# Cross attention of a decoder step: where the samples' softmax, their transposes and the first head's outputs stand in each engine's order

## The chip, the core and the metric

The kernel runs on one core of one Trainium2 chip. The metric is the time of one execution in microseconds (us), lower is better. Three runs of the kernel before took 2050.84, 2054.99 and 2059.64 us, so their median is 2054.99 us. One more execution was profiled: it took 2050.99 us, and its trace has a span of 2049.0 us from the first to the last instruction.

## The reference, cut to what matters

One inference step of a two-layer decoder trunk for a prompt of 512 tokens and for 8 sample tokens that share every weight. Each layer has a mixer, a cross attention over 256 memory rows and a feed-forward part. The change lies in the cross attention, which runs once for each layer, with 4 heads of 256 features; the prompt has one memory, each sample a cache of its own:

```python
def cross_attn(h, mk, mv, w_xq, xq_norm, w_xo):
    q = rmsnorm((h @ w_xq).reshape(b, t, X_HEADS, X_HEAD), xq_norm)
    s = jnp.einsum('bthd,bmhd->bhtm', q, mk) * X_HEAD ** -0.5
    a = jax.nn.softmax(s, axis=-1)
    o = jnp.einsum('bhtm,bmhd->bthd', a, mv).reshape(b, t, D_MODEL)
    return o @ w_xo

xp = xp + cross_attn(rmsnorm(xp, norm_cross[i]), mk, mv, ...)
xs = xs + cross_attn(rmsnorm(xs, norm_cross[i]), cache_mem_k[i], cache_mem_v[i], ...)
```

## The kernel before

The order of the work is written out by hand. Each stage is a block with one instruction list for each engine, and semaphores are the only link between the lists. `attention(i, following)` (L2370) is the stage in question. It follows `out_memory_query(i)`, which makes the queries `q`, the prompt's keys `kv` and values `vm`, and which issues the loads of the samples' eight key caches; it is followed by the product with `w_xo` and the feed-forward part.

PSUM has eight banks. The prompt's scores of heads 0 and 2 go to banks 0 and 1, of heads 1 and 3 to banks 6 and 7. Transposes of the weights go to banks 2 and 3. `out_bank = (4, 0, 4, 6)` is the first of two banks for the outputs of each head. The samples' scores of all heads lie in bank 4.

- TensorE (PE): `scores(h)` (L2440) is 8 products of 128x128 by 128x256 for one head. `sample_scores(b0)` (L2453) multiplies the spread-out sample queries `one_query` with the cache of sample `b0`, in the order `KEY_ORDER = (7, 4, 5, 0, 1, 2, 3, 6)`; it waits for that cache's load. `transposes(h)` (L2471) turns the normalised weights of a head, `outputs(h)` (L2487) multiplies them with the values, in two halves `e` of 128 features with a bank each. `row_transposes(bank)` (L2481) turns the samples' weights `row`. `sample_values(b0)` (L2462) multiplies them with the value caches.
- ScalarE (ACT): `exp(h)` (L2542) in four pieces, the samples' exponent into `row` (L2569), `transposed(h)` (L2552) copies the turned weights out of PSUM, L2576 spreads the samples' turned weights over `one_weight`, `high(h)` (L2559) copies an output to `src_hi`.
- VectorE (DVE): `maxima(h)` (L2595), `normalised(h)` (L2602), the samples' maximum (L2622, L2623) and normalisation (L2626, L2627), `kept(h)` (L2609) for `src_lo`, and `split` (L562) of the next weights.
- GpSimd (POOL): zeroes `one_query` (L2425) and, once the last scores are there, `one_weight` (L2428), which lies where the prompt's keys lie.
- SyncE (SP): issues the load of the value cache of a sample once its key cache has been used (L2417), since the two share a place.

PE's list is scores(0), last_head_sums, scores(1), a wait for the spread queries, five sample scores, transposes(0), three sample scores, scores(2), transposes(1), scores(3), a wait for the normalised `row`, row_transposes(5), a wait for L2576, outputs(0), transposes(2), outputs(1), transposes(3), outputs(2), four sample values, outputs(3), four sample values. ACT's is exp(0), exp(1), transposed(0), exp(2), the samples' exponent, transposed(1), L2576, exp(3), high(0), transposed(2), and so on. DVE's is maxima(0), the copy of the sample queries into `one_query` (L2617), maxima(1), normalised(0), normalised(1), the samples' maximum, maxima(2), the samples' normalisation, maxima(3), normalised(2), kept(0), normalised(3), kept(1), and so on.

Of the kernel before, what the change touches and what calls it, by code (L numbers as in the profile page):

```python
# [21 lines left out]
ACT = mybir.ActivationFunctionType  # L22
# [312 lines left out]
class Kernel:  # L335
# [2034 lines left out]
    def attention(self, i, following):  # L2370
# [5 lines left out]
        nc = self.nc  # L2376
# [16 lines left out]
        def diagonal(t):  # L2393
            return t.rearrange("p (g x) -> p g x", g=KT)[:, :, 0:33 * B - 32:33]
# [7 lines left out]
        def by_head(bank, j):  # L2402
            return self.ps[:, bank, j * P:(j + 1) * P].rearrange("p (h x) -> p h x", x=32)[:, :, 0:B]
# [5 lines left out]
        with self.stage() as block:  # L2409
# [21 lines left out]
            def _(pe):  # L2431
# [52 lines left out]
                                                  self.const("ident"))  # L2484
                    ins.then_inc(self.sample_tensor.sem, 1)

                def outputs(h):  # L2487
                    pe.wait_ge(self.scalar_out.sem, self.scalar_out.at(h + 1))
                    if h % 2:
                        pe.wait_ge(self.exp_ready.sem, self.exp_ready.at(3 + h // 2))  # L2490
                    elif h:
                        pe.wait_ge(self.vector_out2.sem, self.vector_out2.at(h - 1))
                    for e in range(2):
                        for m in range(2):
                            ins = nc.tensor.matmul(self.ps[:, out_bank[h] + e, :], vm[:, m, (2 * h + e) * P:(2 * h + e + 1) * P],  # L2495
                                                   pt[h % 2][:, m], start=m == 0, stop=m == 1)
                    ins.then_inc(self.tensor_out2.sem, 1)

                scores(0)
                last_head_sums()  # L2500
# [6 lines left out]
                    sample_scores(b0)  # L2507
                scores(2)
                transposes(1)
                scores(3)  # L2510
                pe.wait_ge(self.sample_vector.sem, self.sample_vector.at(3))
                row_transposes(5)
                pe.wait_ge(self.sample_scalar.sem, self.sample_scalar.at(2))
                outputs(0)
                transposes(2)
                outputs(1)
                transposes(3)
# [22 lines left out]
            @block.scalar  # L2540
            def _(act):
                def exp(h):  # L2542
                    p = h % 2
                    act.wait_ge(self.maxima_ready.sem, self.maxima_ready.at(h + 1))
                    if h >= 2:
                        act.wait_ge(self.tensor_out.sem, self.tensor_out.at(h - 1))
                    for t in range(NC):
                        ins = nc.scalar.activation(pr[p][:, t], self.ps[:, score_bank[p] + t // 2, (t % 2) * MEM:(t % 2 + 1) * MEM],
                                                   ACT.Exp, bias=top[p][:, t:t + 1], scale=scale, accum_out=total[p][:, t:t + 1])
                        self.act.step(ins) if t < NC - 1 else self.act.tell(ins, self.exp_ready)  # L2550

                def transposed(h):  # L2552
                    act.wait_ge(self.tensor_out.sem, self.tensor_out.at(h + 1))
                    if h >= 2:
                        act.wait_ge(self.tensor_out2.sem, self.tensor_out2.at(h - 1))
                    self.act.tell(nc.scalar.activation(pt[h % 2].rearrange("p a b -> p (a b)"), self.banks(2, 2), ACT.Copy),
                                  self.scalar_out)

                def high(h):  # L2559
                    act.wait_ge(self.tensor_out2.sem, self.tensor_out2.at(h + 1))  # L2560
                    nc.scalar.activation(self.src[0][:, 2 * h:2 * h + 2, 0:T], self.ps[:, out_bank[h]:out_bank[h] + 2, :], ACT.Copy).then_inc(
                        self.source_hi.sem, 1)

                exp(0)
                exp(1)
                transposed(0)
                exp(2)
                act.wait_ge(self.sample_vector.sem, self.sample_vector.at(2))
                self.act.tell(nc.scalar.activation(row, self.ps[:, 4, 0:256], ACT.Exp, bias=stop, scale=scale,  # L2569
                                                   accum_out=stotal), self.sample_scalar)  # L2570
                transposed(1)
                act.wait_ge(self.pool_out.sem, self.pool_out.at(2))
                act.wait_ge(self.sample_tensor.sem, self.sample_tensor.at(1))
                for m in range(2):
                    own = diagonal(one_weight)[:, m * HP:(m + 1) * HP]
                    ins = nc.scalar.activation(own, by_head(5, m), ACT.Copy)  # L2576
                self.act.tell(ins, self.sample_scalar)
                exp(3)
                high(0)
                transposed(2)  # L2580
                high(1)
                transposed(3)
                high(2)
                high(3)
                act.wait_ge(self.values_used.sem, self.values_used.at(B))
                self.act.tell(nc.scalar.activation(row, self.ps[:, 0, 0:256], ACT.Copy), self.sample_scalar)
                act.wait_ge(self.sample_tensor.sem, self.sample_tensor.at(2))
                for j in range(2):
                    ins = nc.scalar.activation(sample_tiles(self.src[0], j), by_head(1, j), ACT.Copy)
                ins.then_inc(self.source_hi.sem, 1)  # L2590

            @block.vector
            def _(dve):
                self.after(dve, dve=1)
                def maxima(h):  # L2595
                    p = h % 2
                    dve.wait_ge(self.scores_ready.sem, self.scores_ready.at(h + 1))
                    self.dve.step(nc.vector.tensor_reduce(
                        top[p], self.banks(score_bank[p], 2).rearrange("p (t m) -> p t m", t=NC), AX.X, ALU.max))
                    self.dve.tell(nc.vector.tensor_scalar(top[p], top[p], -scale, None, ALU.mult), self.maxima_ready)  # L2600

                def normalised(h):  # L2602
                    p = h % 2
                    dve.wait_ge(self.exp_ready.sem, self.exp_ready.at(h + 1))
                    self.dve.step(nc.vector.reciprocal(total[p], total[p]))
                    self.dve.tell(nc.vector.tensor_tensor(pr[p], pr[p], total[p].unsqueeze(2).to_broadcast([P, NC, MEM]),
                                                          ALU.mult), self.vector_out)

                def kept(h):  # L2609
                    dve.wait_ge(self.source_hi.sem, his + h + 1)  # L2610
                    self.dve.tell(nc.vector.tensor_tensor(self.src[1][:, 2 * h:2 * h + 2, 0:T], self.ps[:, out_bank[h]:out_bank[h] + 2, :],
                                                          self.src[0][:, 2 * h:2 * h + 2, 0:T].bitcast(F32), ALU.subtract),
                                  self.vector_out2)

                maxima(0)
                dve.wait_ge(self.pool_out.sem, self.pool_out.at(1))
                self.dve.tell(nc.vector.tensor_copy(diagonal(one_query), q[:, :, T:N]), self.sample_vector)  # L2617
                maxima(1)
                normalised(0)
                normalised(1)  # L2620
                dve.wait_ge(self.keys_used.sem, self.keys_used.at(B))
                self.dve.step(nc.vector.tensor_reduce(stop, self.ps[:, 4, 0:256], AX.X, ALU.max))  # L2622
                self.dve.tell(nc.vector.tensor_scalar(stop, stop, -scale, None, ALU.mult), self.sample_vector)  # L2623
                maxima(2)
                dve.wait_ge(self.sample_scalar.sem, self.sample_scalar.at(1))
                self.dve.step(nc.vector.reciprocal(stotal, stotal))  # L2626
                self.dve.tell(nc.vector.tensor_scalar(row, row, stotal, None, ALU.mult), self.sample_vector)  # L2627
                maxima(3)
                normalised(2)
                kept(0)  # L2630
                normalised(3)
                kept(1)
                self.split(dve, following.at)
                kept(2)
                kept(3)
                self.split(dve, following.at + 1)
                dve.wait_ge(self.source_hi.sem, his + HP + 1)
                for j in range(2):
                    ins = nc.vector.tensor_tensor(sample_tiles(self.src[1], j), by_head(1, j),
                                                  sample_tiles(self.src[0], j).bitcast(F32), ALU.subtract)  # L2640
                self.dve.step(ins)
# [1200 lines left out]
```

## Time and profile before

| | before |
|---|---|
| median of 3 runs (lowest to highest) | 2054.99 us (2050.84 to 2059.64) |
| the profiled execution: its time, its span | 2050.99 us, 2049.0 us |
| PE busy | 1953.4 us (95%) |
| DVE, ACT, POOL busy | 1181.3, 488.0, 229.0 us |
| mean granted clock of TensorE | 0.978 of full speed |
| cross attention of layer 0 | about 550 to 605 us of the span |
| cross attention of layer 1 | about 1566 to 1618 us of the span |

The page gives shares over the whole span; they hide the attention stages, which take 5% of it. Such a stage is read from the chain of waits (what each step was released by, followed back from the end) and from the timeline of each engine, where a bracket behind a row is the idle time just before it and what ended it. Rows of a timeline join neighbouring instructions of the same line; the end of a matmul is modelled and overlaps the next by some 0.16 us, so starts are compared with starts. Times in rows are us from the start of the span, except "us to landing" of a transfer, which counts from its issue.

### The profile page before, as it was taken

The numbers are of one execution on the slowest core, as the hardware profiler recorded it, in microseconds if no ns is written. First come the engines' busy times: TensorE is split into PE (matmuls) and PEld (weight loads), VectorE is DVE, ScalarE is ACT, GpSimd is POOL, SyncE is SP. The second block draws the span as 40 slices with busy tenths as digits, with TensorE's granted clock in tenths as the row PEclk, the third lists the DMA queues.
The fourth block names the chain that finished last, engine by engine and source line by source line (L and its number), as shares of the span: only waits on it lengthen the run. The fifth ranks groups of instructions, "written<-read, shape, count | busy, mean of one in ns | idle before, by whom it ended". The sixth has DMA issues, their size and how long they took to land.

```text
span 2049.0 us, 39390 instructions
## 1 busy us (share of the span) xinstructions
PE 1953.4 (95%) x17453; PEld 1823.5 (89%) x17453; DVE 1181.3 (58%) x1476; ACT 488.0 (24%) x820; POOL 229.0 (11%) x215
## 2 busy tenths in 40 slices
PE   8999889989999999999999988888899999999999
PEld 8998768878969999999999975587888699999999
DVE  6885675477546555554467447554864565555532
ACT  2322543242232111110022045444322321111000
POOL 1210131022102000001110011031321010000000
PEclk9999998999999999999999999889999999999999
DMA  5222320025452222232222232302355422222321
GB/s 211 83 83 76 101 76 3 2 105 191 155 232 91 93 92 92 92 109 87 82 86 93 82 127 90 125 15 88 141 188 207 184 93 93 92 91 96 101 98 56
DMA packets 55278, 215.38 MB, mean 105 GB/s; under 512 B 6770, under 2 KB 9458, under 8 KB 48626
## 3 DMA queue, kind: packets, MB, share of 16 engines
q1 hardware_dynamic: 55154, 213.59, 30.4%
q8 instruction: 94, 1.54, 0.3%
q14 instruction: 30, 0.25, 0.0%
HBM read 198.07 MB, written 15.50 MB: 104 GB/s over the span
## 4 chain that ended last, share of the span: by engine, by line
PE 83%; DVE 9%; ACT 3%; issue 2%; DMA 1%; POOL 1%; SPq 0%; DVEq 0%; ACTq 0%; POOLq 0%
PE ps L602 62%; PE ps L304 2%; PE ps L889 2%; PE ps L2495 1%; PE ps L1935 1%; PE ps L1928 1%; DVE w_lo L575 1%; PE ps L1325 1%; PE ps L2884 1%; DMA h<-in_mem_k 1%; DVE mx_lo L675 1%; PE ps L2466 1%; DVE w_hi L573 1%; POOL spare L982 1%; PE ps L2132 1%
## 5 line engine op out<-in xcount | busy, mean ns | idle before, releaser
L602 PE MATMUL ps<-mx_hi,w_hi 128*128 128x260 f32 x2560 | 519.1, 284 | 8.5 <-DVE w_lo L575 7.5
L602 PE MATMUL ps<-mx_hi,w_lo 128*128 128x260 f32 x2560 | 516.4, 283 | 0.0
L602 PE MATMUL ps<-mx_lo,w_hi 128*128 128x260 f32 x2560 | 515.9, 283 | 0.0
L602 PEld LDWEIGHTS ps<-mx_hi,w_hi 128*128 128x128 f32 x2560 | 396.2, 189 | 10.7 <-DVE w_lo L575 7.5
L602 PEld LDWEIGHTS ps<-mx_hi,w_lo 128*128 128x128 f32 x2560 | 395.6, 189 | 0.0
L602 PEld LDWEIGHTS ps<-mx_lo,w_hi 128*128 128x128 f32 x2560 | 394.6, 189 | 0.0
L573 DVE CAST w_hi<-w 128x1024 fp32r<-128x1024 f32 (+1 forms) x240 | 181.9, 758 | 284.2 <-PE ps L602 274.5
L575 DVE TENSOR_TENSOR w_lo<-w,w_hi 128x1024 fp32r<-128x1024 f32 (+1 forms) x240 | 310.4, 1294 | 8.2
L602 PE MATMUL ps<-hid_hi,w_hi 128*128 128x260 f32 x704 | 141.8, 283 | 0.0
L602 PE MATMUL ps<-hid_hi,w_lo 128*128 128x260 f32 x704 | 141.7, 283 | 0.0
L602 PE MATMUL ps<-hid_lo,w_hi 128*128 128x260 f32 x704 | 141.3, 282 | 0.0
L706 DVE TENSOR_TENSOR spare<-ps,rstd 128x520 f32<-128x520 f32 x88 | 61.3, 696 | 136.6 <-PE ps L602 136.0
L681 POOL TENSOR_TENSOR spare<-spare,spare 128x520 f32<-128x520 f32 x35 | 67.1, 1918 | 534.0 <-ACT spare L669 533.8
L714 DVE TENSOR_TENSOR x<-x,ps 128x520 f32<-128x520 f32 x48 | 33.4, 696 | 136.9 <-PE ps L602 136.9
L602 PEld LDWEIGHTS ps<-hid_lo,w_hi 128*128 128x128 f32 x704 | 108.6, 188 | 0.0
L602 PEld LDWEIGHTS ps<-hid_hi,w_hi 128*128 128x128 f32 x704 | 108.4, 188 | 0.0
L602 PEld LDWEIGHTS ps<-hid_hi,w_lo 128*128 128x128 f32 x704 | 108.4, 188 | 0.0
L602 PE MATMUL ps<-src_hi,w_hi 128*128 128x260 f32 x464 | 95.7, 285 | 3.3 <-ACT src_hi L1181 3.3
L602 PE MATMUL ps<-src_lo,w_hi 128*128 128x260 f32 x464 | 95.5, 285 | 0.0
L602 PE MATMUL ps<-src_hi,w_lo 128*128 128x260 f32 x464 | 95.1, 284 | 0.0
L663 ACT ACTIVATE mx_hi<-x,par 128x520 fp32r<-128x520 f32 x48 | 34.8, 732 | 244.3 <-DVE x L714 240.2
L1122 ACT ACTIVATE spare<-spare 128x520 f32<-128x520 f32 x44 | 28.2, 641 | 268.4 <-DVE spare L706 268.4
(517 smaller groups left out, 2641.2 us busy)
## 6 DMA issues: line engine op xcount, KB each, us to landing
w<-in_w_gu SPq DMA_DIRECT2D x88, 512.0 KB, 3.6
w<-in_w_in SPq DMA_DIRECT2D x56, 512.0 KB, 3.7
w<-in_w_down SPq DMA_DIRECT2D x32, 704.0 KB, 4.0
w<-in_w_xkv SPq DMA_DIRECT2D x32, 512.0 KB, 3.7
scr<-in_mem_k SPq DMA_DIRECT2D x10, 1024.0 KB, 7.6
scr<-in_mem_v SPq DMA_DIRECT2D x10, 1024.0 KB, 19.8
w<-in_w_out SPq DMA_DIRECT2D x16, 512.0 KB, 6.8
w<-in_w_xq SPq DMA_DIRECT2D x16, 512.0 KB, 4.5
```

The source lines that it names most:

```text
L304: ins = k.nc.tensor.matmul(k.ps[:, bank, 0:MEM], self.raw[x][:, t], self.rows[:, t], start=t == 0, stop=t == KT - 1)
L573: nc.vector.tensor_copy(hi, raw).then_inc(self.weights_hi.sem, 1)
L575: nc.vector.tensor_tensor(lo, raw, hi.bitcast(F32), ALU.subtract).then_inc(self.weights_split.sem, 1)
L602: ins = nc.tensor.matmul(self.ps[:, 2 * (o % 2) + s, 0:b - a], w[:, k, :], v[:, x, a:b], start=first, stop=last)
L663: self.nc.scalar.activation(self.mx[0][:, o], self.x[:, o], ACT.Copy, scale=gain[:, o:o + 1]).then_inc(self.x_hi.sem, 1)
L675: self.nc.vector.scalar_tensor_tensor(self.mx[1][:, o], self.x[:, o], gain[:, o:o + 1], self.mx[0][:, o].bitcast(F32), ALU.mult, ALU.subtr ...
L681: eng.tensor_tensor(self.acc, self.sq[0] if o == 1 else self.acc, self.sq[o % 3], ALU.add).then_inc(self.x_summed.sem, 1)
L706: self.nc.vector.tensor_tensor(out, self.pair(2 * (o % 2)), self.rstd[:].rearrange("p (s n) -> p s n", s=2), ALU.mult).then_inc(self.produ ...
L714: self.nc.vector.tensor_tensor(x, x, self.pair(2 * (o % 2)), ALU.add).then_inc(self.product_read[o % 2].sem, 1)
L889: ins = nc.tensor.matmul(self.ps[:, 2 * (u // 4) + m, :], mem[:, x, lo_m:hi_m], w[:, k, :], start=x == 0 and n == 0, stop=x == KT - 1 and ...
L982: nc.gpsimd.tensor_tensor(self.mem_acc, self.mem_sq[:, 0] if k == 1 else self.mem_acc, self.mem_sq[:, k], ALU.add).then_inc(self.mem_summe ...
L1122: nc.scalar.activation(gate, gate, ACT.Silu).then_inc(self.silu_done.sem, 1)
```

## The change

It moves instructions in the lists of PE, ACT and DVE of the attention stage and removes or adds no arithmetic. On DVE the copy into `one_query` stands ahead of maxima(0), and the samples' normalisation ahead of maxima(2). On ACT the samples' exponent stands ahead of exp(2), and L2576 reads bank 4. On PE the row transposes stand ahead of scores(3) and write bank 4, out of which the samples' exponent has been read by then; the outputs of head 0 are issued half by half: the half in bank 5 behind scores(3), then the wait for L2576, then the half in bank 4.

```diff
-                def outputs(h):
+                def outputs(h, parts=(0, 1)):
                     pe.wait_ge(self.scalar_out.sem, self.scalar_out.at(h + 1))
...
-                    for e in range(2):
+                    for e in parts:
                         for m in range(2):
                             ins = nc.tensor.matmul(self.ps[:, out_bank[h] + e, :], vm[:, m, (2 * h + e) * P:(2 * h + e + 1) * P],
                                                    pt[h % 2][:, m], start=m == 0, stop=m == 1)
-                    ins.then_inc(self.tensor_out2.sem, 1)
+                    if 0 in parts:
+                        ins.then_inc(self.tensor_out2.sem, 1)
...
                 scores(2)
                 transposes(1)
+                pe.wait_ge(self.sample_vector.sem, self.sample_vector.at(3))
+                row_transposes(4)
                 scores(3)
-                pe.wait_ge(self.sample_vector.sem, self.sample_vector.at(3))
-                row_transposes(5)
+                outputs(0, (1,))
                 pe.wait_ge(self.sample_scalar.sem, self.sample_scalar.at(2))
-                outputs(0)
+                outputs(0, (0,))
                 transposes(2)
...
                 transposed(0)
-                exp(2)
                 act.wait_ge(self.sample_vector.sem, self.sample_vector.at(2))
                 self.act.tell(nc.scalar.activation(row, self.ps[:, 4, 0:256], ACT.Exp, bias=stop, scale=scale,
                                                    accum_out=stotal), self.sample_scalar)
+                exp(2)
                 transposed(1)
                 act.wait_ge(self.pool_out.sem, self.pool_out.at(2))
                 act.wait_ge(self.sample_tensor.sem, self.sample_tensor.at(1))
                 for m in range(2):
                     own = diagonal(one_weight)[:, m * HP:(m + 1) * HP]
-                    ins = nc.scalar.activation(own, by_head(5, m), ACT.Copy)
+                    ins = nc.scalar.activation(own, by_head(4, m), ACT.Copy)
                 self.act.tell(ins, self.sample_scalar)
                 exp(3)
...
-                maxima(0)
                 dve.wait_ge(self.pool_out.sem, self.pool_out.at(1))
                 self.dve.tell(nc.vector.tensor_copy(diagonal(one_query), q[:, :, T:N]), self.sample_vector)
+                maxima(0)
                 maxima(1)
...
-                maxima(2)
                 dve.wait_ge(self.sample_scalar.sem, self.sample_scalar.at(1))
                 self.dve.step(nc.vector.reciprocal(stotal, stotal))
                 self.dve.tell(nc.vector.tensor_scalar(row, row, stotal, None, ALU.mult), self.sample_vector)
+                maxima(2)
                 maxima(3)
```

## Rows read from the trace of the kernel before

**Rows 1.** The page, part 4: shares of the whole span's chain, by engine.
```profile
PE 83%; DVE 9%; ACT 3%; issue 2%; DMA 1%; POOL 1%; SPq 0%; DVEq 0%; ACTq 0%; POOLq 0%
```
**Rows 2.** The chain's shares by line between 700 and 1000 us.
```profile
by line: PE ps L602 100.1%
```
**Rows 3.** Chain of waits, layer 0, 545 to 612 us: start, length, what.
```profile
551.51 15.46 DMA h<-in_mem_k
...
576.61 1.56 DVE c L2627
...
585.32 3.44 PE ps L2495 x8
```
**Rows 4.** PE's timeline, layer 0: start, length, line, operation, count [idle before <- releaser].
```profile
559.24 1.07 PE L2457 MATMUL ps<-c,o 128*32 128x256 f32 x16 [1.19 <-DVE o L2617]
...
567.01 1.07 PE L2457 MATMUL ps<-h,o 128*32 128x256 f32 x16 [0.36 <-DMA h<-in_mem_k]
...
572.44 3.62 PE L2448 MATMUL ps<-c 128*128 128x256 f32 x16
578.22 0.44 PE L2483 MATMUL ps<-cst,c 128*128 128x128 f32 x2 [2.15 <-DVE c L2627]
579.14 5.31 PE L2495 MATMUL ps<-c 128*128 128x512 f32 x8 [0.48 <-ACT c L2576]
584.28 1.04 PE L2477 MATMUL ps<-cst,c 128*128 128x128 f32 x8
...
588.59 1.04 PE L2477 MATMUL ps<-cst,c 128*128 128x128 f32 x8
```
**Rows 5.** Windows of layer 0: busy PE, PEld, DVE, ACT, POOL; PEclk; DMA; GB/s.
```profile
576.10:579.10 3.00, 0.44 (x2) 0.20 (x2) 2.62 (x3) 1.55 (x5) 1.80 (x1) 0.98 1.00 421
579.10:582.60 3.50, 3.46 (x5) 1.53 (x6) 1.89 (x4) 2.26 (x8) 0.00 (x0) 0.53 1.02 428
```
**Rows 6.** PE's timeline, layer 1.
```profile
1582.19 1.05 PE L2457 MATMUL ps<-h,o 128*32 128x256 f32 x16
...
1587.60 3.62 PE L2448 MATMUL ps<-c 128*128 128x256 f32 x16
...
1594.29 3.70 PE L2495 MATMUL ps<-c 128*128 128x512 f32 x8 [0.48 <-ACT c L2576]
1597.83 1.04 PE L2477 MATMUL ps<-cst,c 128*128 128x128 f32 x8
...
1602.14 1.04 PE L2477 MATMUL ps<-cst,c 128*128 128x128 f32 x8
```
**Rows 7.** Timelines of DVE, ACT and POOL, layer 0, one engine after the other.
```profile
558.96 0.22 DVE L2617 COPY o<-c 128x64 f32<-128x64 f32 x1
...
568.68 0.15 DVE L2623 TENSOR_SCALAR c<-c 128x1 f32<-128x1 f32 x1
...
585.67 1.23 DVE L2611 TENSOR_TENSOR src_lo<-ps,src_hi 128x1024 fp32r<-128x1024 f32 x1 [4.57 <-ACT src_hi L2561]
...
587.14 1.22 DVE L2606 TENSOR_TENSOR c<-c 128x1024 f32<-128x1024 f32 x1
...
578.77 0.31 ACT L2576 ACTIVATE c<-ps 128x32 f32<-128x32 f32 x2 [1.40 <-PE ps L2483]
579.71 0.47 ACT L2548 ACTIVATE c<-ps,c 128x256 f32<-128x256 f32 x1 [0.62 <-ACT c L2576]
...
581.87 0.19 ACT L2548 ACTIVATION_READ_ACCUMULATOR c<-ps,c 128x1 f32 x1
584.54 1.02 ACT L2561 ACTIVATE src_hi<-ps 128x1024 fp32r<-128x1024 f32 x1 [2.48 <-PE ps L2495]
...
576.21 1.80 POOL L2428 MEMSET c<- 128x2048 f32 x1 [21.85 <-PE ps L2448]
```
**Rows 8.** The last key cache's load, layer 1: its issue, and KB and us to landing.
```profile
1567.19 0.45 SPq L2367 DMA_DIRECT2D h<-in_mem_k  x1
...
h<-in_mem_k SPq DMA_DIRECT2D x1, 1024.0 KB, 14.6
```

## Prediction, made before the changed kernel ran

> **What bounds the kernel now.** I read the page's chain first: 83% of the span is PE [rows 1], so a change is worth what it takes out of PE's order, and only where PE stands still. Behind the attention stage the chain is PE alone: between 700 and 1000 us it is the weight products and nothing else [rows 2]. So a microsecond saved in attention is not eaten by a later wait; it comes out at the end, once for each layer.
>
> Next I read the stage itself, in the chain of layer 0 [rows 3] and PE's timeline [rows 4]. The reader is to see four places where PE stands. (1) Ahead of the first sample scores it waits 1.19 us for DVE's copy L2617. (2) Ahead of the last sample scores it waits 0.36 us for key cache 6, whose load was issued at 551.51 and landed 15.46 us later [rows 3]. (3) Behind scores(3) it waits 2.15 us for the normalised `row` (L2627). (4) It waits 0.48 us more for L2576 ahead of outputs(0). Places 3 and 4 are the target. The clock adds to them: over the three us around them it is still granted 0.98, over the 3.5 us behind them 0.53 [rows 5], which is 1.2 GHz instead of 2.4. So outputs(0) takes 579.14 to 584.28, 5.14 us [rows 4], where layer 1, with the same 0.48 us wait ahead of it, takes 1594.29 to 1597.83, 3.54 us [rows 6].
>
> **The change, part by part.** I follow the start of transposes(3), which is the last place where something other than PE can come late: 588.59 us in layer 0 [rows 4], 1602.14 us in layer 1 [rows 6].
>
> The front. The copy ahead of maxima(0) removes wait 1, and delays maxima(0), exp(0) and normalised(0) by the copy's 0.22 us [rows 7]. Everything PE wins there it loses again at key cache 6: in layer 0 PE already waits for it, so the gain up to scores(2) is 0. In layer 1 that cache is issued at 1567.19 and lands 14.6 us later [rows 8], at 1581.79, and its scores start at 1582.19 [rows 6]: at most 0.40 us can be won. I take 0.35, nearest to that row because wait 1 is three times as long as what is needed.
>
> The samples' softmax. The samples' maximum is finished at 568.68 + 0.15 = 568.83 us [rows 7], some 8 us before L2627 starts at 576.61 [rows 3]. Today the exponent stands behind exp(2), which must first wait for scores(2) and maxima(2). Moved ahead, exponent and normalisation run while PE is busy with scores(2). Even if L2627 keeps its present 1.56 us [rows 3], `row` is there at about 571.3 (568.83, some 0.7 for the exponent as for a piece of exp, 0.2 for the reciprocal, 1.56: an estimate). PE wants it only behind transposes(1), where scores(3) starts today, at 572.44 [rows 4]. So this costs nothing; if the cover went, maxima(2) and exp(2) would be late by the excess. Wait 3 is gone.
>
> The row transposes ahead of scores(3). Two transposes of the kind of which eight take 584.45 to 585.32 us, 0.87 us (outputs(0) starts at 579.14 and lasts 5.31 [rows 4], outputs(1) starts at 585.32 [rows 3]): 0.22 us, now on PE's path ahead of scores(3). Scores(3) of layer 0 then ends at 572.44 + 3.62 + 0.22 = 576.28.
>
> What is late next. L2576 doesn't only need the turned `row`; it writes into `one_weight`, which POOL zeroes only after scores(3). That memset started 0.15 us behind scores(3) (576.06 to 576.21) and takes 1.80 us [rows 7]: so 576.43 to 578.23. This wait was hidden behind L2627 and becomes the one that ends last. ACT stands at it, and behind it on ACT are exp(3) and high(0). PE bridges most of it with the half of outputs(0) in bank 5: half of 3.54 us at full clock [rows 6], 1.77 us. With 0.05 us of handover (an estimate from 578.77 + 0.31 = 579.08 on ACT to 579.14 on PE [rows 4, 7]), L2576 runs 578.28 to 578.59, and the second half starts at 578.65, ends at 580.42. Then transposes(2), 0.87, and outputs(1), 3.44 [rows 3]: PE is ready for transposes(3) at 584.73.
>
> The other side of transposes(3) is ACT and DVE. Exp(3) follows L2576 at 578.64 and lasts 2.35 us (579.71 to 581.87 + 0.19 [rows 7]): to 580.99. High(0) starts at 581.04, kept(0) 1.13 us later (584.54 to 585.67), and normalised(3) is finished 2.69 us after that (585.67 to 587.14 + 1.22) [rows 7]: 584.86, handed over at 584.91. So transposes(3) goes from 588.59 to 584.91: 3.68 us, of which 5.14 - 3.54 = 1.60 is the clock. The new limit lies only 0.18 us behind PE.
>
> Layer 1 in the same way: scores(3) ends at 1587.60 - 0.35 + 0.22 + 3.62 = 1591.09 [rows 6], the memset at 1593.04, L2576 at 1593.40, exp(3) at 1595.80, normalised(3) at 1599.67, transposes(3) starts at 1599.72 instead of 1602.14: 2.42 us.
>
> The sum: 3.68 + 2.42 = **6.10 us**. Against the profiled execution's 2050.99 us that is 2044.9. The median of the runs shown is 4.00 us above the profiled one, so I predict 2054.99 - 6.10 = **2048.9 us**.
>
> The one price that the trace bounds badly is the clock. The rows show the same kind of gap followed by half speed in layer 0 and by full speed in layer 1. The Trainium skill (TensorE: Matmul & The Clock Gate, Part 1: The HAM clock gate) says that the activity monitor behind the clock runs on a schedule of its own that does not start with the kernel, so how many matmuls run slow varies from run to run. The two layers agree with it. By it, the 1.60 us of layer 0 would be part of the gain only in some runs, and the sum would lie between 4.5 and 6.1 us.
>
> **The rivals.**
>
> *The low clock stays, in another place.* PE still stands at key cache 6, now for about 1 us in layer 0 (0.36 before plus part of wait 1), and 0.65 us between the halves. If a stretch like that of layer 0 follows in layer 0, 1.60 us is lost: 2050.5. If in both layers, 3.2: 2052.1. For it: the 0.53 in layer 0 [rows 5]. Against it: no standstill of the new order is as long as the 2.15 + 0.48 us of today [rows 4]. Nothing excludes the other side either: if the typical run of before has low stretches in both layers, 1.6 us more is won: 2047.3.
>
> *The memset takes the place of the row wait entirely.* Its 1.80 us was measured beside L2627; beside maxima(3) it may be slower. If it took twice as long, 1.80 us a layer would be lost, since exp(3) and the second half both follow it: a gain of 2.5, 2052.5. For it: all depends on one POOL row [rows 7]. Against it: nothing in the new order runs on POOL beside it.
>
> *Slower: value loads get in the way of key cache 6.* The sample scores start 1.2 us earlier, each of them lets SP issue a 1 MB value load, and key cache 6 is still under way then. The transfers already run at 421 to 428 GB/s with a DMA share of 1 [rows 5], so each load that got ahead of it would delay it, scores(2) and all behind by some 2.5 us (1.05 MB by 421 GB/s). Slower than before begins where 6.1 / 2 = 3.05 us a layer are lost, or 1.2 loads ahead of it; with two a layer, 10 - 6.1 = 3.9 us is lost: 2058.9. For it: 14.6 and 15.46 us to landing [rows 3, 8] show a queue that is full. Against it: the value loads are issued later than key cache 6 in any case, in the same queue.
>
> *It does nothing.* If the samples' weights were not what outputs(0) waits for, the time would stay at 2055. The bracket behind L2483 names L2627 [rows 4], so this is weak.
>
> **How the numbers follow.** Forecast 0.62 (2048.9). Low clock in another place 0.17 (2050.5 to 2052.1), a clock that gives more than counted 0.07 (2047.3 or less), the memset 0.07 (2052.5), value loads ahead of the key cache 0.05 (2058.9), nothing 0.02. The range holds all but the value loads and the far tails. Three runs of one kernel lie 4.2 below to 4.7 above their median, so a median of a few runs can be off by some 3. From a gain of 2.5 to 8 and that scatter I get 2043 to 2056. A difference of 0.5%, 10.3 us, is about what a measurement of this kernel can tell from no change. The forecast of 6.1 us lies within it. Faster by more than that needs the clock's extra and a lucky median: 0.14. Slower by more than that needs over three loads a layer ahead of the key cache, or a stretch of low clock that no row of this stage shows: 0.03. That leaves 0.83.
>
> **What would show it.** Right: no wait for L2627 ahead of L2483; row transposes directly behind transposes(1); the memset's end, then L2576, then the second half of outputs(0) within 0.1 us each; PE waiting some 0.65 us there; key cache 6 ending a wait of about 1 us in layer 0, and scores(2) starting at 568.0 as before; transposes(3) waiting at most some 0.3 us for normalised(3), 3.5 us earlier in layer 0 and 2.4 in layer 1. Wrong: a later landing of key cache 6, a memset much longer than 1.80, a granted clock near 0.5 anywhere in the second half, or a gain inside attention that does not reach the end of the span.

## The result, and the profile after

The changed kernel took 2042.16 us (median of 5 runs, 2038.84 to 2044.92), beside 2054.99 us for the kernel before (5 runs, 2050.78 to 2059.64). The ratio is 0.9939, with a 95% interval of 0.9919 to 0.9958. That is 12.8 us, where 6.1 were forecast and 2043 to 2056 us were given as the range. The direction was right, the size was not.

The two profiled executions differ by less: 2050.99 and 2044.92 us, spans 2049.0 and 2042.9 us, 6.1 us apart. So these traces don't show 12.8 us. That their difference equals the forecast is chance: attention is 6.7 us shorter in the second and the rest of the span 0.6 us longer. Much of what follows is about the difference between one execution and many.

The changed kernel's page (span; part 1, busy us; part 2, granted clock in 40 slices):

```profile
span 2042.9 us, 39390 instructions
...
PE 1956.6 (96%) x17453; PEld 1826.6 (89%) x17453; DVE 1179.1 (58%) x1476; ACT 487.9 (24%) x820; POOL 229.0 (11%) x215
...
PEclk9999988999999999999999999799899999999999
```

PE's timeline of the changed kernel in layer 0, to be laid beside [rows 4]:

```profile
556.92 1.07 PE L2457 MATMUL ps<-c,o 128*32 128x256 f32 x16
...
562.10 1.09 PE L2477 MATMUL ps<-cst,c 128*128 128x128 f32 x8 [0.66 <-DVE c L2608]
...
565.10 1.07 PE L2457 MATMUL ps<-h,o 128*32 128x256 f32 x16
566.10 3.72 PE L2448 MATMUL ps<-c 128*128 128x256 f32 x16
...
570.53 0.38 PE L2483 MATMUL ps<-cst,c 128*128 128x128 f32 x2
570.75 3.62 PE L2448 MATMUL ps<-c 128*128 128x256 f32 x16
574.20 1.88 PE L2495 MATMUL ps<-c 128*128 128x512 f32 x4
576.77 1.98 PE L2495 MATMUL ps<-c 128*128 128x512 f32 x4 [0.69 <-ACT c L2578]
578.59 1.04 PE L2477 MATMUL ps<-cst,c 128*128 128x128 f32 x8
...
583.02 1.09 PE L2477 MATMUL ps<-cst,c 128*128 128x128 f32 x8
```

The waits of 1.19 and 2.15 us are gone. In their place stand 0.66 us for normalised(0) (L2608) and 0.69 us for L2576, which has moved to L2578. The row transposes (L2483) follow transposes(1) at once. In layer 1 the part from scores(2) on is the same to 0.01 us:

```profile
1579.08 3.72 PE L2448 MATMUL ps<-c 128*128 128x256 f32 x16
...
1589.75 1.99 PE L2495 MATMUL ps<-c 128*128 128x512 f32 x4 [0.69 <-ACT c L2578]
...
1596.00 1.09 PE L2477 MATMUL ps<-cst,c 128*128 128x128 f32 x8
```

What ends the 0.69 us is read on the other engines (timelines of DVE, ACT and POOL, layer 0, beside [rows 7]):

```profile
567.88 0.35 DVE L2628 TENSOR_SCALAR c<-c 128x256 f32<-128x256 f32 x1
...
575.73 0.61 DVE L2602 TENSOR_SCALAR c<-c 128x4 f32<-128x4 f32 x1
...
576.40 0.31 ACT L2578 ACTIVATE c<-ps 128x32 f32<-128x32 f32 x2 [1.54 <-POOL c L2428]
...
574.52 1.81 POOL L2428 MEMSET c<- 128x2048 f32 x1 [21.22 <-PE ps L2448]
```

ACT now waits 1.54 us for POOL's memset, which in its turn starts when scores(3) is done. And the granted clock stays full over the place where layer 0 had 0.53 before [rows 5] (windows of the changed kernel; busy PE, PEld, DVE, ACT, POOL, then clock, DMA share, GB/s):

```profile
576.00:579.10 3.10, 2.41 (x10) 1.33 (x10) 1.75 (x3) 2.57 (x10) 0.32 (x1) 1.00 1.00 423
```

### The profile page after: what moved, and what is told of

Its sections match the earlier page's. It is cut to its first block, busy times and chain, and to the rows that moved or that the text cites. A ratio compares the mean times of both kernels' runs of the same rounds, so it can differ in the third digit from the quotient of the medians.

```text
span 2042.9 us, 39390 instructions
## 1 busy us (share of the span) xinstructions
PE 1956.6 (96%) x17453; PEld 1826.6 (89%) x17453; DVE 1179.1 (58%) x1476; ACT 487.9 (24%) x820; POOL 229.0 (11%) x215
## 3 DMA queue, kind: packets, MB, share of 16 engines
q8 instruction: 94, 1.54, 0.3%
## 4 chain that ended last, share of the span: by engine, by line
PE 84%; DVE 9%; ACT 3%; issue 2%; POOL 1%; DMA 1%; SPq 0%; DVEq 0%; ACTq 0%; POOLq 0%
PE ps L602 63%; PE ps L304 2%; PE ps L889 2%; PE ps L2495 1%; PE ps L1928 1%; PE ps L1935 1%; PE ps L2448 1%; DVE w_lo L575 1%; PE ps L1325 1%; PE ps L2466 1%; DVE mx_lo L675 1%; DVE w_hi L573 1%; POOL spare L982 1%; PE ps L2132 1%; DVE scr L2728 1%
```

## The experiments

Two lengths are compared in all traces. "Attention" is the time on PE's timeline from the first product of scores(0) (L2448) to the first product with `w_xo` (L633), in each layer. "outputs(0)" is put down as at half speed where its row shows it (4.9 us or more instead of 3.7). "Cache 6" is the time from issue to landing of the load of key cache 6.

| kernel | attention, layer 0 / 1 (us) | outputs(0) at half speed in | cache 6, layer 0 / 1 (us) |
|---|---|---|---|
| before | 54.47 / 52.29 | layer 0 | 15.5 / 14.6 |
| e7_before_b (before again) | 53.02 / 54.81 | layer 1 | 15.6 / 15.8 |
| e8_before_c (before again) | 53.99 / 54.62 | both | 14.7 / 15.7 |
| changed | 50.02 / 49.99 | none | 14.6 / 14.6 |
| e1_again (changed again) | 50.01 / 49.90 | none | 14.6 / 14.6 |
| e9_after_c (changed again) | 50.26 / 49.84 | none | 14.9 / 14.4 |
| e2_front | 53.78 / 51.92 | layer 0 | 15.0 / 14.6 |
| e3_back | 51.33 / 50.39 | none | 16.0 / 15.0 |
| e4_fill | 52.87 / 52.29 | none | 15.4 / 14.6 |
| e5_whole | 53.48 / 51.88 | layer 0 | 14.9 / 15.0 |
| e6_early_zero | 49.47 / 49.29 | none | 14.9 / 14.7 |
| e10_early_b | 49.31 / 49.04 | none | 14.7 / 14.5 |
| e11_swap | 49.76 / 49.85 | none | 14.6 / 14.8 |
| e12_early_swap | 48.88 / 49.10 | none | 14.7 / 14.9 |

**The changed kernel again (e1_again), no edit.** The question was the size.

> The changed kernel once more, for its size and a second trace. Theory A (the attention rows of the two profiled executions carry the gain, 4.5 us in layer 0 and 2.4 in layer 1, and what the medians show beyond that is chance of the clock in the mixers): 6 to 8 us faster than before, a ratio of about 0.9965. Theory B (the typical execution of before loses more in attention than its profiled one did, or the change acts on later stages): about 12 us faster again, a ratio of about 0.994.

Measured: 2045.53 us (9 runs) beside 2052.22 us for before (32 runs), ratio 0.9961 (0.9947 to 0.9975). Theory A's size, 6.7 us; its attention is that of the first trace to 0.1 us. Theory B's 12 us did not come again.

**Only the copy (e2_front).**

```diff
-                maxima(0)
                 dve.wait_ge(self.pool_out.sem, self.pool_out.at(1))
                 self.dve.tell(nc.vector.tensor_copy(diagonal(one_query), q[:, :, T:N]), self.sample_vector)
+                maxima(0)
                 maxima(1)
```

> Before, with the copy into one_query ahead of maxima(0) and nothing else. Theory A: 0.3 to 1.2 us faster, since PE loses again at key cache 6, or at normalised(0), what it wins at the first wait. Theory B: several us, if key cache 6 lands later in most executions of before than in the profiled one.

Measured: 2049.69 us (12 runs) beside 2052.22, ratio 0.9981 (0.9969 to 0.9993): 1.4 to 6.4 us faster, above the 0.3 to 1.2 us of theory A. Its attention is only 0.69 and 0.37 us shorter than in the first trace of before, but 2.0 us shorter in the two layers than in the mean of the three traces of before; 1.2 us of that lie between the starts of scores(1) and scores(2), where the copy acts, and the rest is the clock, low in one of its two stages. PE's timeline in layer 0 shows where the copy's gain ends, at normalised(0) (L2606) and at cache 6:

```profile
555.70 1.07 PE L2457 MATMUL ps<-c,o 128*32 128x256 f32 x16
...
560.89 1.09 PE L2477 MATMUL ps<-cst,c 128*128 128x128 f32 x8 [0.67 <-DVE c L2606]
...
564.27 1.07 PE L2457 MATMUL ps<-h,o 128*32 128x256 f32 x16 [0.42 <-DMA h<-in_mem_k]
```

**All but the copy (e3_back).** The changed kernel with these lines turned back:

```diff
+                maxima(0)
                 dve.wait_ge(self.pool_out.sem, self.pool_out.at(1))
                 self.dve.tell(nc.vector.tensor_copy(diagonal(one_query), q[:, :, T:N]), self.sample_vector)
-                maxima(0)
```

> The changed kernel with the copy into one_query left behind maxima(0). Theory A: 4.5 to 6 us faster than before. Theory B, clock form: 10 us or more, since the long wait behind scores(3) is gone here too and with it the low clock of most executions.

Measured: 2045.84 us (12 runs), ratio 0.9961 (0.9946 to 0.9975), 6.4 us faster by the medians, between the two theories. In its trace, attention is 1.3 and 0.4 us longer than in the changed kernel: wait 1 is back and cache 6 landed 16.0 us after its issue in layer 0, so that PE waited for it:

```profile
561.48 1.07 PE L2457 MATMUL ps<-c,o 128*32 128x256 f32 x16 [1.19 <-DVE o L2619]
...
569.72 1.07 PE L2457 MATMUL ps<-h,o 128*32 128x256 f32 x16 [0.83 <-DMA h<-in_mem_k]
```

**The wait filled (e4_fill).** Before, with PE kept at work in wait 3:

```diff
                 scores(3)
+                for _ in range(8):
+                    nc.tensor.matmul(self.ps[:, 5, 0:P], self.const("ones"), self.const("ident"), start=True, stop=True)
                 pe.wait_ge(self.sample_vector.sem, self.sample_vector.at(3))
                 row_transposes(5)
```

> Before, with eight products of two constant 128x128 tiles on PE (into bank 5, which is overwritten behind them) in the wait for the samples' row, some 1.8 us of work where PE stands still for 2.15; the path stays as it was. It leaves only the effect on the clock. Theory A: 0 to 1.6 us faster (layer 0's half-speed stretch goes in those executions that have it). Theory B, clock form: 4 to 6 us faster, since the wait lets the clock fall in both layers of most executions.

Measured: 2051.08 us (12 runs) beside 2052.22, ratio 0.9993 (0.9977 to 1.0008). That is 1.1 us, theory A's size, and by its interval anything from 1.6 us slower to 4.7 us faster. PE's timeline, layer 0:

```profile
573.63 1.95 PE L2512 MATMUL ps<-cst 128*128 128x128 f32 x16
575.94 0.44 PE L2483 MATMUL ps<-cst,c 128*128 128x128 f32 x2 [0.37 <-DVE c L2629]
576.87 3.70 PE L2495 MATMUL ps<-c 128*128 128x512 f32 x8 [0.48 <-ACT c L2578]
580.40 1.04 PE L2477 MATMUL ps<-cst,c 128*128 128x128 f32 x8
```

The row transposes still wait for DVE, and the path is as long as before; but outputs(0) takes 576.87 to 580.40, 3.53 us, against 5.14 in layer 0 of before [rows 4]. Attention of layer 0 is 1.60 us shorter than in the first trace of before, of layer 1 the same. That is the price of the low clock, taken alone. That the filling prevents the low clock is not shown: it rests on two stages of one trace, and 2 of the 6 stages of before ran at full clock without it.

**The outputs whole (e5_whole).** The changed kernel without the two halves:

```diff
-                outputs(0, (1,))
                 pe.wait_ge(self.sample_scalar.sem, self.sample_scalar.at(2))
-                outputs(0, (0,))
+                outputs(0)
```

> The changed kernel with the outputs of head 0 issued whole behind the wait for L2576. The row transposes and the samples' softmax stay ahead. If the half in bank 5 covers the wait for the memset, as both theories of the changed kernel's trace have it, PE stands about 2.4 us behind scores(3) again, and transposes(3) comes some 1.6 us later in each layer than in the changed kernel: attention 3.2 us longer in the two layers, 3.4 us shorter than before at the same clock; up to 1.6 us more in a layer where the clock falls in that gap. If the half changes nothing (ACT and DVE set transposes(3) anyway), attention stays as in the changed kernel.

Measured: 2049.59 us (12 runs) beside 2052.17 (29 runs), ratio 0.9990 (0.9979 to 1.0001). The gap is back; PE's timeline in layer 0 and in layer 1:

```profile
576.54 5.40 PE L2495 MATMUL ps<-c 128*128 128x512 f32 x8 [2.40 <-ACT c L2577]
...
1581.72 3.72 PE L2448 MATMUL ps<-c 128*128 128x256 f32 x16
...
1592.39 3.70 PE L2495 MATMUL ps<-c 128*128 128x512 f32 x8 [2.40 <-ACT c L2577]
...
1600.24 1.04 PE L2477 MATMUL ps<-cst,c 128*128 128x128 f32 x8
```

Its windows over the same places, clock in the third column from the right:

```profile
576.50:580.00 3.50, 3.46 (x5) 1.44 (x6) 1.08 (x1) 2.26 (x8) 0.00 (x0) 0.55 1.01 426
1592.30:1595.80 3.50, 3.41 (x8) 1.58 (x9) 1.14 (x1) 2.30 (x9) 0.00 (x0) 1.00 1.03 433
```

The same 2.40 us gap was followed by a clock of 0.55 in one layer and of 1.00 in the other. In layer 1, without a low stretch, attention is 51.88 us, 1.9 longer than in the changed kernel. In before, scores(2) of layer 1 starts at 1583.17:

```profile
1583.17 3.72 PE L2448 MATMUL ps<-c 128*128 128x256 f32 x16
```

From scores(2) to transposes(3) e5_whole takes 1600.24 - 1581.72 = 18.52 us there, before 1602.14 [rows 6] - 1583.17 = 18.97 and the changed kernel 16.92, all at full clock. So of 2.05 us a layer the half in bank 5 carries 1.60, the size expected, and softmax and transposes ahead alone only 0.45: they put the wait for the memset in the place of the wait for `row`. Beside before at the same clock the two layers are only 1.9 us shorter, not the 3.4 expected.

**Before, two more traces (e7_before_b, e8_before_c), no edit.**

> The kernel before once more, for a second trace of it. Theory A (scatter lies in the mixers, attention costs the same but for one low stretch): attention of layer 0 takes 52.9 us without a low stretch or 54.5 with one, layer 1 52.3. Theory B (its typical execution loses more in attention): over 54 us in both layers.

> The kernel before, for a third trace, read in the same way: theory A wants 52.9 or 54.5 us in layer 0 and 52.3 in layer 1, theory B more than 54 us in both.

Measured: 2050.71 and 2051.74 us (8 runs each). Neither theory fits. The three traces of before have outputs(0) at half speed in layer 0, in layer 1, and in both. PE's timeline of e7_before_b, layers 0 and 1:

```profile
578.15 3.70 PE L2495 MATMUL ps<-c 128*128 128x512 f32 x8 [0.48 <-ACT c L2576]
...
1592.06 5.40 PE L2495 MATMUL ps<-c 128*128 128x512 f32 x8 [0.48 <-ACT c L2576]
```

And of e8_before_c, layers 0 and 1:

```profile
574.75 5.40 PE L2495 MATMUL ps<-c 128*128 128x512 f32 x8 [0.48 <-ACT c L2576]
...
1589.08 5.31 PE L2495 MATMUL ps<-c 128*128 128x512 f32 x8 [0.48 <-ACT c L2576]
```

That is 4 stages of 6 at half speed, where the forecast counted 1 of 2. Over all kernels with a gap of more than 2 us there (before three times, e2_front, e5_whole) it is 6 of 10 stages, over the nine traces without it (with e4_fill, where it is filled) none of 18. Attention is 107.7 us in the mean of three traces of before (both layers together), 100.0 in the mean of three of the changed kernel: 7.7 us, of which 2.2 is the clock ((1.60 + 1.69 + 1.70 + 1.60) / 3, each as outputs(0)'s length less 3.54).

**The zeroes early (e6_early_zero, e10_early_b).** The changed kernel with `one_weight` in two free places, zeroed right behind `one_query`:

```diff
-        one_weight = self.flat(self.X_KV)[:, 0:KT * B * 32]
+        one_weight = [self.cut(2048 * 5, 4 * B * 32).rearrange("p (g x) -> p g x", g=4), self.w[:, :, KT * P:KT * P + 256]]
...
-                pool.wait_ge(self.stored.sem, self.stored.count)
-                pool.wait_ge(self.scores_ready.sem, self.scores_ready.at(HP))
-                self.pool.tell(nc.gpsimd.memset(one_weight, 0.0), self.pool_out)
+                self.pool.step(nc.gpsimd.memset(one_weight[0], 0.0))
+                self.pool.tell(nc.gpsimd.memset(one_weight[1], 0.0), self.pool_out)
...
```

> The changed kernel with one_weight in two places that are free during attention, so that POOL zeroes it right behind one_query and not after scores(3). If the memset is the new limit: L2576 directly behind transposed(1), no wait between the halves of outputs(0), maxima(3)'s small L2602 back at 0.17 us from 0.61, exp(3) and transposes(3) about 0.78 us earlier in each layer, attention 1.5 us shorter in the two layers than in the changed kernel. If it is not (maxima(3) or PE would come last anyway): no difference over 0.3 us a layer.

> one_weight zeroed early, in two free places, beside the changed kernel on one chip. From its trace, 0.65 us a layer less in attention: 1.3 us faster than the changed kernel, 8.5 to 9 faster than before.

Measured: 2042.39 us (6 runs) beside 2052.17, ratio 0.9952 (0.9937 to 0.9968); again 2042.51 us (6 runs) beside 2051.80 (12 runs), 0.9954 (0.9938 to 0.9969). In e6's PE timeline outputs(0) runs in one piece, behind no wait:

```profile
574.83 3.60 PE L2494 MATMUL ps<-c 128*128 128x512 f32 x8
...
579.14 3.60 PE L2494 MATMUL ps<-c 128*128 128x512 f32 x8
582.88 1.09 PE L2476 MATMUL ps<-cst,c 128*128 128x128 f32 x8
```

On DVE the small operation of maxima(3), now L2601, is back at 0.17 us:

```profile
576.36 0.17 DVE L2601 TENSOR_SCALAR c<-c 128x4 f32<-128x4 f32 x1
```

Attention is 0.6 to 0.9 us shorter in each layer than in the changed kernel, near the 0.65 to 0.78 expected. The memset was the new limit.

**The changed kernel a third time (e9_after_c), no edit.**

> The changed kernel beside the next three on the same chip, and a third trace of it. Theory A' (attention is 5.2 us shorter at full clock, and outputs(0) runs at half speed in more than half of the attention stages of before and in none of the changed kernel): 50.0 us of attention in both layers, no low stretch in either, 7 to 8 us faster than before. Theory C (the 12.8 us of the first five runs are the true size): 11 us or more faster.

Measured: 2042.98 us (7 runs) beside 2051.80 (12 runs), ratio 0.9960 (0.9945 to 0.9975), 8.8 us by the medians, 5.1 to 11.3 by the interval: theory A' within it, theory C at its edge. Its trace has no low stretch.

**normalised(3) ahead of kept(0) (e11_swap, and with the early zeroes e12_early_swap).**

```diff
                 normalised(2)
-                kept(0)
                 normalised(3)
+                kept(0)
                 kept(1)
```

> The changed kernel with normalised(3) ahead of kept(0) on DVE, which takes high(0) and kept(0) out of what transposes(3) waits for. In the changed kernel's trace PE is ready at 582.90 and transposes(3) starts at 583.02: 0.1 us a layer, not to be told from it by time; the bracket for L2608 ahead of transposes(3) should be gone. If something else holds transposes(3), it stays.

> Both: one_weight zeroed early and normalised(3) ahead of kept(0). With the zeroes early, PE is ready for transposes(3) at 582.58 and starts it at 582.88, so 0.3 us a layer more than the early zeroes alone: attention 49.1 us in layer 0 and 49.0 in layer 1, about 2 us faster than the changed kernel.

Measured: 2042.58 us, ratio 0.9954 (0.9936 to 0.9972), and 2041.47 us, 0.9948 (0.9930 to 0.9967), 6 runs each beside 2051.80. PE's timeline of e11_swap has transposes(3) directly behind outputs(1), 3.43 us after its start, where the changed kernel needs 3.56 (579.46 to 583.02):

```profile
578.03 3.60 PE L2495 MATMUL ps<-c 128*128 128x512 f32 x8
581.46 1.04 PE L2477 MATMUL ps<-cst,c 128*128 128x128 f32 x8
```

So DVE did hold transposes(3), by 0.1 us, as forecast. Both edits together take attention to 98.0 us in the two layers, 2.0 less than the changed kernel. By time the four kernels of that comparison (2042.98, 2042.51, 2042.58, 2041.47) can't be told apart; the shorter attention is shown in the traces alone.

## Why the prediction was wrong in size and in its front, and right behind scores(2)

**The sum beside the rows.** The forecast's 6.10 us has three terms: the front 0.35, the low clock 1.60, and the order behind scores(2) 4.15 (3.68 - 1.60 and 2.42 - 0.35). In the mean of three traces of each kernel attention gives 1.5, 2.2 and 4.0, together 7.7 us. So the front was short by 1.2 us and the clock by 0.6, and behind scores(2) 0.2 less came. The other 5 us of the measured 12.8 stand in no trace; they are taken up under the base and the scatter.

**The path behind scores(2): right.** From scores(2) to transposes(3) the working gave 584.91 - 568.01 = 16.90 us; measured is 583.02 - 566.10 = 16.92 in layer 0 and 1596.00 - 1579.08 = 16.92 in layer 1. The memset took 1.81 us where 1.80 was taken from before, PE's wait between the halves 0.69 where 0.65 was forecast. L2627, now L2628, takes 0.35 us away from the memset, where 1.56 was kept as the bound; it was hidden by either.

**The clock: the term that was mis-sized.** The sum took 1.60 us, the one outputs(0) at half speed in one trace, as the share of the low clock. Three traces of before have 4 stages in 6 at half speed, so the mean is 2.2 us an execution, and no trace of the changed kernel has one. The rule of the Trainium skill that was weighed there (TensorE: Matmul & The Clock Gate, Part 1: The HAM clock gate: the activity monitor's schedule does not start with the kernel) agrees with e5_whole, where the same gap cost 1.7 us in one layer and nothing in the other. The prediction drew from it that the term might be smaller; it named the other side, low stretches in both layers of a typical execution, with a chance of 0.07. That case did come, in 1 trace of 3, and the clock gave 0.6 us more than the term.

**The front: the step that failed.** "In layer 0 PE already waits for it, so the gain up to scores(2) is 0" took key cache 6's landing as fixed. It isn't. These are the starts of scores(1) and scores(2) in layer 0 of before, on PE's timeline:

```profile
554.43 3.62 PE L2448 MATMUL ps<-c 128*128 128x256 f32 x16
...
568.01 3.72 PE L2448 MATMUL ps<-c 128*128 128x256 f32 x16
```

And this is scores(1) of the changed kernel, whose scores(2) starts at 566.10:

```profile
553.37 3.62 PE L2448 MATMUL ps<-c 128*128 128x256 f32 x16
```

From the one to the other it was 568.01 - 554.43 = 13.58 us and is 566.10 - 553.37 = 12.73: 0.85 us won where 0 was forecast. PE gives back 0.66 us of wait 1 at normalised(0), a wait that the working did not have, and comes to cache 6 just as that lands: the load took 14.6 us from its issue, not 15.46. With 15.46 it would have landed at 565.91 instead of 565.05, and the gain would have been the forecast's 0. Its issue in the SP queue of the changed kernel, layer 0:

```profile
550.45 0.44 SPq L2367 DMA_DIRECT2D h<-in_mem_k  x1
```

The same load in the view of transfers, with KB and us to landing:

```profile
h<-in_mem_k SPq DMA_DIRECT2D x1, 1024.0 KB, 14.6
```

In layer 1, where the first trace of before had 14.6 us already, 0.35 was forecast and 0.31 came (13.01 to 12.70 us); the other two traces of before have 15.8 and 15.7 us there, and more to win. In the mean of six stages of each kernel, scores(1) to scores(2) went from 13.48 to 12.72 us, so the front is worth 1.5 us an execution. One trace's landing time was taken for the kernel's.

**The rival on the slower side: refuted, and turned round.** It had the earlier value loads delay cache 6. In the table, cache 6 lands 15.3 us after its issue in the mean of the five traces with the copy behind maxima(0) (10 loads, 14.6 to 16.0) and 14.7 in the nine with the copy ahead (18 loads, 14.4 to 15.0). In the mean it comes earlier, not later. Why was not tried.

**The base and the scatter.** The prediction stood on the median of three runs of before, 2054.99. All 94 runs of before in this study have a median of 2052.0 us (2046.2 to 2059.6); all 21 of the changed kernel 2043.7 (2038.8 to 2048.1). The difference is 8.3 us, with an interval of 6.6 to 9.7 by drawing from these runs again and again. It agrees with the 7.7 us of the attention rows and not with 12.8: in the first comparison the five runs of before lay 3.0 us above that median, the five of the changed kernel 1.6 below theirs. Outside attention no trace shows a gain: up to scores(0) of layer 0, and from the first product with `w_xo` of layer 0 to scores(0) of layer 1, the three traces of the changed kernel are 0.7 and 0.8 us longer in the mean than the three of before. Drawing five of each at random gives 12.8 or more about 2 times in 100. A few us of the first comparison are therefore most likely chance of which executions it caught, but that is argued, not shown: it ran apart from the others, and whether something else differed there stays open. The range was too narrow at its lower end because it allowed 3 us for a median's scatter and 8 us for the largest gain, with the base itself 3 us high. The prediction had put 0.14 on a gain of more than 10.3 us, by the clock's extra and a lucky median; the front was not among its reasons.

**What did not decide.** The memset did not slow down beside maxima(3) (1.81 us), no low stretch came in another place of the stage (granted clock 1.00 in both attention stages of all three traces of the changed kernel), and behind the stage nothing ate the gain: from the first product with `w_xo` in layer 1 to the end it is 430.9 us in all 14 traces.

## What to carry to other kernels

A wait on TensorE costs its length and, some of the time (here in 6 stages of 10), the half speed of what follows; where one trace shows half speed behind a gap, or one landing time of a load, get the share or the spread from several executions before a sum is made of it. When a wait is to be filled, look for what the released instruction needs besides the wait that is removed: here a memset nobody waited for became the limit, and independent work moved into the gap was worth more than the earlier result. Where a kernel's runs scatter by 0.6%, a forecast of 0.3% needs a base of more than three runs.

## What the chip showed that was not expected

The row normalisation, 128x256 from SBUF to SBUF, took 1.55 us beside POOL's memset and 0.35 us away from it, while a maximum over PSUM took 1.22 us beside the memset in the changed kernel, as it did behind the memset in the kernel before. In the changed kernel the one held up is a 128x4 operation: L2602 took 0.61 us instead of 0.17 and ended at 576.34, when the memset had ended at 574.52 + 1.81 = 576.33; with the zeroes early it is back at 0.17. The Trainium skill (SBUF — State Buffer, SBUF: two separate sides) calls the port pair that VectorE, in its modes that use two ports, shares with GpSimd an exclusive lock that the later instruction waits for in full. These rows agree that the operation is held until the memset ends, down to 128x4 elements. They don't show the mode, and no full run behind the wait: the 128x256 operation ends at 576.61 + 1.55 = 578.16, 0.15 us after the memset [rows 7], the 128x4 one 0.01 us after it.

The landing of a transfer went with what was issued behind it: cache 6 landed 0.6 us earlier in the mean in the traces where the value loads behind it were issued about 1.2 us sooner. That the one causes the other is not shown, and no run here shows a reason.
